# A new order of the first four output tiles of every stage, and weight splits and square sums moved around the normalisation

### What is the reference?

```python
D_MODEL, SEQ, DEPTH = 1024, 512, 2

def _rms(x):
    return x * lax.rsqrt(jnp.mean(x * x, axis=-1, keepdims=True) + EPS)

def _layer_norm(x, g, b):
    mu = jnp.mean(x, -1, keepdims=True)
    xc = x - mu
    var = jnp.mean(xc * xc, -1, keepdims=True)
    return xc * lax.rsqrt(var + NORM_EPS) * g + b

# first stack: for layer 0 and 1
h = h + mixer(rms_norm(h, norm_mix[layer]))          # hn @ w_in comes first in each mixer
h = h + conv_ffn(rms_norm(h, norm_ffn[layer]))       # hn @ w_up comes first
# second stack: feed-forward, mixer, feed-forward, each followed by a layer norm of the sum
def _swiglu(h, w_gu, w_down):
    gate, up = jnp.split(h @ w_gu, 2, axis=-1)
    return (jax.nn.silu(gate) * up) @ w_down
```

### What does the change do?

In `two_by_half` the first half takes two pieces for each row pair (tiles 0 and 1), and pieces of the third tile behind the third and fourth pair; the second half takes three pieces for each pair, and the fourth tile at the end. The sums of the second half now stand behind ten pieces and not six. The two splits of the second chunk's weights move from the end of the first half to its third and fourth row pair. After mixers the splits of the first chunk's weights move out of the norm, to the end of the mixer's output product. In the norms after grouped feed-forwards the square sums 4 and 5 move behind the second row pair.

```diff
@@ -810,15 +810,21 @@
                     if v == 1 and j == KT // 2 - 1:
                         mm.then_inc(chunk_done if m else half_done, 1)
 
-                together = (0, 0), (0, 1), (1, 0), (0, 2), (1, 1), (0, 3), (1, 2), (1, 3)
-                for v in range(2):
-                    for m, j in sorted(together) if v else together:
-                        two_tiles(v, 0, m, j)
-                        if v == 0 and m == 0 and j == 3 :
+                for j in range(KT // 2):
+                    for m in range(2):
+                        two_tiles(0, 0, m, j)
+                        if m == 0 and j == 3:
                             sums(n, ln_run, 1)
-                    for m in range(2):
-                        for j in range(KT // 2):
-                            two_tiles(v, 1, m, j)
+                    if j >= 2:
+                        for k in range(3) if j == 2 else (3,):
+                            two_tiles(0, 1, 0, k)
+                for j in range(KT // 2):
+                    two_tiles(0, 1, 1, j)
+                for j in range(KT // 2):
+                    for tile in range(3):
+                        two_tiles(1, tile // 2, tile % 2, j)
+                for j in range(KT // 2):
+                    two_tiles(1, 1, 1, j)
 
             def token_major(c, g, s, p):
 
@@ -1773,8 +1779,8 @@
                         late()
                     if j in late_in:
                         late_in[j]()
-                if split:
-                    split()
+                    if split and j >= 2:
+                        split(j - 2)
                 norm_root(n, ln, 1)
                 for j in range(KT // 2):
                     high(j, 1)
@@ -1802,7 +1808,9 @@
                 if ln is not None:
                     first_squares(n)
                 square_of(n, 4)
+                split_half(c0 + 4, 0, 0)
                 square_of(n, 5)
+                split_half(c0 + 4, 0, 1)
                 tail_square(n, 6, 0)
                 tail_square(n, 7, 0)
 
@@ -2424,14 +2432,14 @@
                         act.activation(slot(m)[:, t] if m == TAIL else sq[:, 1, t], h[:, m, t], ACT.Square).then_inc(tail_sq[v], 1)
             act.wait_ge(consts_in, 48)
             act.copy(wbah[:, :], wba[:, :]).then_inc(S("wba_hi"), 1)
-            next_split = lambda c: lambda: split_hi(c, 1)
+            next_split = lambda c: lambda m: split_half(c, 1, m)
             norm(0, gain=at["gain0"], first=(0, 0), split=next_split(1))
             mixer0()
-            norm(1, gain=at["gain1"], late=lambda: late_out(1), first=(C_FF0, 0), split=next_split(C_FF0 + 1))
+            norm(1, gain=at["gain1"], late=lambda: late_out(1), split=next_split(C_FF0 + 1))
             ffn(C_FF0, G_FF0, 0, 2, None, 0)
             norm(2, gain=at["gain2"], late=lambda: tail_square(2, 7, 1), first=(C_LRU, 0), split=next_split(C_LRU + 1))
             lru()
-            norm(3, gain=at["gain3"], late=lambda: late_out(3), first=(C_FF1, 0), split=next_split(C_FF1 + 1))
+            norm(3, gain=at["gain3"], late=lambda: late_out(3), split=next_split(C_FF1 + 1))
             ffn(C_FF1, G_FF1, 1, 4, None, 1)
             norm(4, final=True, gain=at["gain4"], late=lambda: tail_square(4, 7, 1), late_at=0, first=(C_L, 0), split=next_split(C_L + 1))
             for l in range(LAYERS):
@@ -2440,7 +2448,7 @@
                 grouped_ffn(c0, g0, 0, n, l)
                 norm(n, l, k_ln=0, late_in={1: lambda: tail_square(n, 6, 1), 3: lambda: tail_square(n, 7, 1)}, first=(c0 + FS_C, 0), split=next_split(c0 + FS_C + 1))
                 mixer2(l, c0 + FS_C, n + 1, 2 + l)
-                norm(n + 1, l, k_ln=1, late=lambda: late_out(n + 1), first=(c0 + FS_C + M2_C, 0), split=next_split(c0 + FS_C + M2_C + 1))
+                norm(n + 1, l, k_ln=1, late=lambda: late_out(n + 1), split=next_split(c0 + FS_C + M2_C + 1))
                 grouped_ffn(c0 + FS_C + M2_C, g0 + FF_G + M2_G, 1, n + 2, l)
                 norm(n + 2, l, k_ln=2, late_in={1: lambda: tail_square(n + 2, 6, 1), 3: lambda: tail_square(n + 2, 7, 1)}, last=l == LAYERS - 1,
                      first=None if l == LAYERS - 1 else (c0 + LAYER_C, 0), split=None if l == LAYERS - 1 else next_split(c0 + LAYER_C + 1))
@@ -2534,12 +2542,14 @@
                             late[0]()
                         if v == 0 and j in late_in:
                             late_in[j]()
+                        if v == 0 and split and j == 2:
+                            split(0)
 
                 variance(0)
                 inverse(0)
                 half(0)
                 if split:
-                    split()
+                    split(1)
                 variance(1)
                 inverse(1)
                 half(1)
@@ -2609,13 +2619,15 @@
                         for m in (2 * i - 2, 2 * i - 1):
                             if m >= 1:
                                 add_squares(n, m)
-                for m in (4, 5):
-                    add_squares(n, m)
+                add_squares(n, 4)
+                split_half(c0 + 4, 0, 0)
+                add_squares(n, 5)
                 for m in range(2):
                     dve.wait_ge(S("out_half"), 2 * ((n - 1) // 2 if ln is None else ln + 2) + m + 1)
                     tail_residual(n, 6 + m, 0, out_tail(m, 0), ln)
                     if m == 0:
                         tail_add(n, 0)
+                split_half(c0 + 4, 0, 1)
 
             def late_out(c0, n, ln=None):
 
@@ -2958,7 +2970,11 @@
                     dve.wait_ge(chunk_done, d + 4)
                     tail_residual(n, 7, 1, late_bank(1, 7), l)
 
-                return {0: squares, 1: sixth, 2: seventh}
+                def squares_sixth():
+                    squares()
+                    sixth()
+
+                return {1: squares_sixth, 2: seventh}
 
             def mixer0():
                 P0 = at["dt_bias"]
@@ -3509,14 +3525,14 @@
                 dve.tensor_tensor(sq[:, 0, t], sq[:, 0, t], slot(6)[:, t], ALU.add).then_inc(tail_added, 1)
             dve.wait_ge(S("wba_hi"), 1)
             dve.tensor_tensor(wbal[:, :], wba[:, :], f32(wbah[:, :]), ALU.subtract).then_inc(S("set_up"), 1)
-            next_split = lambda c: lambda: split_lo(c, 1)
+            next_split = lambda c: lambda m: split_half(c, 1, m)
             norm(0, gain=at["gain0"], first=(0, 0), split=next_split(1))
             mixer0()
-            norm(1, gain=at["gain1"], late=(lambda: late_out(C_M0 + 16, 1), lambda: tail_add(1, 1)), first=(C_FF0, 0), split=next_split(C_FF0 + 1))
+            norm(1, gain=at["gain1"], late=(lambda: late_out(C_M0 + 16, 1), lambda: tail_add(1, 1)), split=next_split(C_FF0 + 1))
             ffn(C_FF0, G_FF0, 0, 2, None, 0)
             norm(2, gain=at["gain2"], late=(lambda: late_down(C_FF0, 2),), first=(C_LRU, 0), split=next_split(C_LRU + 1))
             lru()
-            norm(3, gain=at["gain3"], late=(lambda: late_out(C_LRU + 10, 3), lambda: tail_add(3, 1)), first=(C_FF1, 0), split=next_split(C_FF1 + 1))
+            norm(3, gain=at["gain3"], late=(lambda: late_out(C_LRU + 10, 3), lambda: tail_add(3, 1)), split=next_split(C_FF1 + 1))
             ffn(C_FF1, G_FF1, 1, 4, None, 1)
             norm(4, final=True, gain=at["gain4"], late=(lambda: late_down(C_FF1, 4),), late_at=0, first=(C_L, 0), split=next_split(C_L + 1))
             for l in range(LAYERS):
@@ -3526,7 +3542,7 @@
                 grouped_ffn(c0, g0, 0, n, l)
                 norm(n, l, late_in=late_group(c0, n, l), first=(c0 + FS_C, 0), split=next_split(c0 + FS_C + 1))
                 mixer2(l, c0 + FS_C, 2 + l)
-                norm(n + 1, l, late=(lambda: late_out(c0 + FS_C + 10, n + 1, l), lambda: tail_add(n + 1, 1)), first=(c0 + FS_C + M2_C, 0), split=next_split(c0 + FS_C + M2_C + 1))
+                norm(n + 1, l, late=(lambda: late_out(c0 + FS_C + 10, n + 1, l), lambda: tail_add(n + 1, 1)), split=next_split(c0 + FS_C + M2_C + 1))
                 grouped_ffn(c0 + FS_C + M2_C, g0 + FF_G + M2_G, 1, n + 2, l)
                 norm(n + 2, l, late_in=late_group(c0 + FS_C + M2_C, n + 2, l), last=l == LAYERS - 1,
                      first=None if l == LAYERS - 1 else (c0 + LAYER_C, 0), split=None if l == LAYERS - 1 else next_split(c0 + LAYER_C + 1))
```

### Where does the old version spend its time?

How to read it: one execution, slowest core, us unless ns; L and a number is a source line. 1 busy time by engine, 2 the same in 40 slices (tenths; PEclk the granted TensorE clock), 3 DMA queues, 4 the chain that set the end, 5 groups by cost and what they waited for, 6 DMA issues and landing times.

```text
span 3395.0 us, 50953 instructions
## 1 busy us (share of the span) xinstructions
PE 3264.5 (96%) x20848; PEld 2827.0 (83%) x20848; DVE 2229.3 (66%) x3238; ACT 1578.9 (47%) x2501; POOL 16.8 (0%) x21
## 2 busy tenths in 40 slices
PE   7999999999999999999999989999999999989998
PEld 6888888888888888999866689998999875688997
DVE  6672666448666537767686577677677667676776
ACT  5324344337444325434466454355444457654443
POOL 0000000001000000000000000000000000000000
PEclk9999999999999999999999999999999999999999
DMA  3211223232232222322211123222222211022222
GB/s 132 81 45 50 98 96 99 97 98 93 75 101 97 98 89 85 117 103 95 74 44 40 38 72 115 100 89 86 100 99 101 75 63 46 14 87 99 95 106 75
DMA packets 82942, 285.82 MB, mean 84 GB/s; under 512 B 9264, under 2 KB 11312, under 8 KB 82224
## 3 DMA queue, kind: packets, MB, share of 16 engines
q1 hardware_dynamic: 81952, 279.08, 24.1%
q0 software_dynamic: 784, 3.80, 0.4%
HBM read 278.66 MB, written 2.10 MB: 83 GB/s over the span
## 4 chain that ended last, share of the span: by engine, by line
PE 84%; DVE 10%; ACT 3%; issue 2%; DMA 1%; DVEq 0%; ACTq 0%
PE gb L767 14%; PE gb L768 13%; PE gb L769 13%; PE gb L979 7%; PE gb L981 7%; PE gb L980 7%; PE pm L767 4%; PE pm L768 4%; PE pm L769 4%; PE gb L1539 2%; DVE wl L2457 2%; PE pm L1576 1%; PE pm L1556 1%; DVE rinv L2487 1%; DVE work_a L3376 1%
## 5 line engine op out<-in xcount | busy, mean ns | idle before, releaser
L767 PE MATMUL gb<-xh,wh 128*128 128x512 f32 (+1 forms) x1952 | 723.9, 371 | 61.7 <-DVE xl L2513 37.6
L768 PE MATMUL gb<-xl,wh 128*128 128x512 f32 (+1 forms) x1952 | 700.4, 359 | 0.0
L769 PE MATMUL gb<-xh,wl 128*128 128x512 f32 (+1 forms) x1952 | 700.2, 359 | 0.0
L2457 DVE TENSOR_TENSOR wl<-wst,wh 128x1024 fp32r<-128x1024 f32 (+3 forms) x396 | 444.8, 1142 | 252.8 <-ACT wh L1699 250.3
L1699 ACT CAST wh<-wst 128x1024 fp32r<-128x1024 f32 (+3 forms) x396 | 379.5, 981 | 443.4 <-DMA wst<-in_weights 443.3
L767 PEld LDWEIGHTS gb<-xh,wh 128*128 128x128 f32 x1952 | 381.7, 196 | 151.6 <-issue 51.5
L768 PEld LDWEIGHTS gb<-xl,wh 128*128 128x128 f32 x1952 | 382.6, 196 | 51.3 <-issue 4.8
L769 PEld LDWEIGHTS gb<-xh,wl 128*128 128x128 f32 x1952 | 382.1, 196 | 51.3
L979 PE MATMUL gb<-hid,wh 128*128 128x256 f32 x912 | 258.4, 283 | 3.5 <-DVE wl L2760 3.5
L767 PE MATMUL gb<-hid,wh 128*128 128x512 f32 (+1 forms) x732 | 257.0, 351 | 2.7 <-DVE wl L2457 1.2
L979 PE MATMUL gb<-xh,hid 128*128 128x256 f32 x912 | 258.2, 283 | 0.0
(11 more groups left out here) (475 smaller groups left out, 6334.8 us busy)
## 6 DMA issues: line engine op xcount, KB each, us to landing
wst<-in_weights SPq DMA_DIRECT2D x300, 512.0 KB, 3.3
work_a<-in_weights SPq DMA_DIRECT2D x152, 512.0 KB, 4.1
wst<-in_weights SPq DMA_DIRECT2D x62, 384.0 KB, 3.0
wst<-in_weights SPq DMA_DIRECT2D x28, 320.0 KB, 3.0
h<-in_x_t SPq DMA_DIRECT2D x2, 1024.0 KB, 6.3
work_a<-work_a POOLq DMA_DIRECT2D x8, 256.0 KB, 3.5
out_t<-h SPq DMA_DIRECT2D x8, 256.0 KB, 2.2
tab<-in_first SPq DMA_DIRECT2D x1, 1760.0 KB, 14.7
```

The costliest lines, as they stand in the source:

```text
L767: pe.matmul(dst, w_hi, x_hi, start=start, stop=False)
L768: pe.matmul(dst, w_hi, x_lo, start=False, stop=False)
L769: return pe.matmul(dst, w_lo, x_hi, start=False, stop=stop)
L2457: dve.tensor_tensor(wl[:, s, m, a], wst[:, s, m, a], f32(wh[:, s, m, a]), ALU.subtract).then_inc(lo_split, 1)
```

### What were the times without the change?

| | |
|---|---|
| time, median of 3 runs | 3392.9 us (3392.31 to 3396.19) |
| profiled execution, its span | 3396.75 us, 3395.0 us |
| TensorE matmul busy | 3264.5 us (96%) |
| TensorE weight load busy | 2827.0 us (83%) |
| VectorE busy | 2229.3 us (66%) |
| ScalarE busy | 1578.9 us (47%) |
| granted TensorE clock, mean | 0.984 |
| chain that ended last | PE 84%, DVE 10%, ACT 3%, issue 2%, DMA 1% |

### What happened to the run time?

New time over old: 1.009, so slower.

The changed kernel takes 3425.9 us (median of 4 runs, 3422.1 to 3426.2) against 3394.1 us before, a ratio of 1.009 with a 95% interval of 1.0074 to 1.0106: 31.8 us slower, where 8 us faster was forecast (3385 from the 3392.9 us above, which are three of the four runs of before). The spans of the profiled executions differ by 28.9 us (3423.9 against 3395.0).

What follows compares the result with a forecast made beforehand. TensorE was taken to bound the kernel, waiting for the normalisation where the change acts. Stage gains summed to about -7 us, to 3386, and 1 us more for surer clocks: 3385 us, range 3371 to 3399.

Steps and rivals of the forecast that it cites:

- The new wait at each stage end: First chunk's weights come free 4.3 us before stage end, not 8.6; next low split needs 6: wait about 1.7 us.
- the sum: Total over stages: -1.1 us twice (early mixers), -1.7 twice, -0.6 twice, the rest near zero: about -7 us.
- way to slower: Later sums and late weights leave gaps that drop the clock: 1.5 us lost in each of ten stages, 3408 us; slower 0.16.
- The drops of the clock in the first half: Most clock drops outside norms after the second mixer kind vanish, with two pieces per row pair; 1 us more gained.
- Three pieces for each row pair: Second half: 16 pieces follow the first row pair, where 13 followed the last, 5.8 us later: 3.7 us less.
- Earlier rows from the moved splits and square sums: First half: removes two 2.3 us split pairs after mixers and a 0.9 us square-sum pair before the second row pair.

### Why was the prediction wrong?

The main cause of the 31.8 us is that the new order of the second half finishes the first weight chunk of each stage only about 4 us before the stage's end, where it was 8.4 us, while what follows this release until TensorE can go on takes 6.6 to 8.6 us in the changed kernel. The kernel before, with nothing but these two signals delayed to the same places, took 3427.1 us against 3393.3.

- **The new wait at each stage end, forecast at about 1.7 us: right mechanism, a term much too small, and the step that failed.** It measured 2.4 to 4.5 us in nine of the ten stages, 31.6 us in all against 4.5. The forecast counted 6 us from the release to the first low split of the next weights (5.6 by the trace of before, 1670.34 to 1675.95) and stopped there. The attention mixer's product waits for the second split as well (release 1670.34, second split ready at 1679.1 in the kernel before: 8.8 us), and in the convolved feed-forwards the next product waits for accumulators that ScalarE begins to read only behind the weight cast (in the first of them, release 408.18, accumulators free at 416.5: 8.3 us). In the other five stages the first split is the right one, but it came 6.6 to 7.4 us after the release, not 6. Before the change the longer chains ended just at the stage's end: TensorE waited 0.45 us in the first case and nothing in the second. A chain that costs nothing may have no slack at all. With these waits nine of the ten stages took 0.1 to 3.1 us longer from their first matmul to the next product, where the sum had six of them 0.6 to 1.7 us shorter and the rest unchanged.
- **The clock behind that wait was left out of the sum.** Behind seven of the nine waits the granted clock stood at 0.50 (1.2 GHz) for 3.4 to 6.8 us, 15.4 us lost in all. The forecast knew the effect from the waits at the stage's start, and put it only into its way to slower.
- **The drops of the clock in the first half "should vanish": half right.** The loss to slow clock in the norms' stages fell from 32.4 to 17.1 us. The loss is the time at 0.50, halved. Of the nine stages that had a drop in the first half five lost it, two had half of it, and two kept it, one of them longer than before: after the first grouped feed-forward 1662 to 1672.5 us now stand at or near 0.50 where 1648 to 1655.5 did. There the wait of 2.95 us before the second row pair fell to 0.57, and a later one is 1.08 us. That two pieces per row pair brought the fall is not shown: with the moved splits and square sums alone the loss was 18.8 us, and the time was that of before (3393.7 us), so a smaller loss in these stages did not come with a gain of its size. One execution of each kernel was traced, and the one of before has the lowest mean clock of its runs (0.984; they go to 0.988), so a part of the fall may be chance.
- **Three pieces for each row pair, forecast to end a layer norm's stage 3.7 us sooner: nearly right.** From the sums to the end of the two chunks it measured 2.0 us less in the RMS norms and 2.1 to 3.8 in the layer norms, 25.5 us in all. But the sums came 13.6 us later over ten stages, 0.5 to 3.0 us in each, so 11.9 us were left. With the second half's order put back, and the first half's kept, the kernel took 3407.1 us: so the first half's order costs 13.7 where nothing is won behind it.
- **Earlier rows from the moved splits and square sums: no gain.** With these moves alone the kernel took 3393.7 us, and the waits for rows were 56.1 us against 54.8. In the second norm the first matmul waits 2.11 us instead of 2.78, but it starts no earlier (389.09 against 389.01 us), though the changed kernel stood 0.9 us ahead at 335 us: a new wait for VectorE of 1.24 us stands at 342.4 us. Whether the moves brought it is open; with them alone it is not at that place, and the first matmul starts at 388.27 us.
- **The way to slower that was named** was this one, with 1.5 us lost per stage and 3408 us. It was some 18 us too mild, for the two sizes above.

In the convolved feed-forwards the order of ScalarE's queue makes the accumulators late. The Trainium skill, "PSUM — Partial Sum Buffer", section "Engine vs sequencer instructions", says that the queues of ScalarE and VectorE are strictly first in, first out. The trace agrees: ScalarE's cast waited 7.54 us for the refill, and the read of accumulators that had been full since about 411.8 us (the stage's end at 415.43 less five pieces of 0.72) began at 415.44, behind it.

Whether late accumulators by themselves, without the late refill, would cost the convolved feed-forwards as much was not run; both hang on the same two signals, and these were delayed together.

### What carries over to other kernels?

When matmuls are reordered so that several outputs grow together, their buffers also come free together: look for what is signalled by the last matmul of each output, and follow that chain to the next product to its end, through every split, cast and drain that it waits for, not to the first one. A chain that ends just in time in the trace of before is a limit, not slack: here 4.3 us taken from a lead of 8.4 us turned 4.5 us of waits into 31.6 over ten stages. Put a price on the clock behind each new wait too.

### What was not expected of the hardware?

The changed kernel has less slow clock in the norms' stages (17.1 us lost, where it was 32.4) and new slow clock at the stage ends (15.4); the mean granted clock of the traced executions is 0.984 for both kernels. The two are not one effect: with the moved splits and square sums alone the first loss was 18.8 us and there was none at the stage ends.

The refills of the weights now run side by side: with two to three of them in flight from 1694 to 1697 us they moved 415 GB/s with the DMA engines fully busy, where one at a time moved 163 to 168 GB/s with half of them busy. Each takes longer (in the attention mixer's stage the second half of the weights took 4.8 us from issue to landing instead of 3.5), but the second half is issued 0.7 us behind the first instead of 2.9, so the chain to the second split was still 0.8 us shorter (8.05 against 8.9 us).
